# Rotary query columns gathered for all heads, rotary key on two token halves, a state product moved

## The edit

Each head's 96 query columns with a second, exchanged rotary copy become: one chunk per layer with the first rotary halves of all eight heads (128 columns) and the second halves (128 columns), and per round one chunk with the two heads' 64 unrotated columns each, beside that round's `w_uk` and `w_uv`. VectorE rotates all heads in six operations on 128 partitions, with cosine and sine tables that are loaded into `o_conv` during the recurrences (`o_conv` is stored earlier, in the RWKV projections); the SyncE queue then copies each head's 16 + 16 rows into the head's query tile. The rotary key chunk holds its columns once, and its matmuls run on two token halves, into the lower and upper 64 partitions of the bank. In the recurrences the product `y2(i, 0)` goes behind the one that makes `w_t`.

```diff
@@ weight stream
-        rope = [piece for at in (0, 64) for piece in ((0, at, of(COL_KR, ROPE)), (0, at + ROPE, of(COL_KR + half, half)),
-                                                      (0, at + ROPE + half, of(COL_KR, half)))]
+        rope = [(0, 0, of(COL_KR, ROPE)), (0, ROPE, of(COL_KR + half, half)), (0, ROPE + half, of(COL_KR, half))]
...
-                pieces += [(3 * i, 0, w_q[:, :, at:at + QK]), (3 * i, QK, w_q[:, :, at + NOPE + half:at + QK]),
-                           (3 * i, QK + half, w_q[:, :, at + NOPE:at + NOPE + half])]
+        w_rope = w_q.rearrange("p k (h n) -> p k h n", n=QK)[:, :, :, NOPE:]
+        rope = [(3 * part + k, None, w_rope[:, k, :, part * half:(part + 1) * half]) for part in range(2) for k in range(3)]
+        rounds = [[(0, i * NOPE, w_q[:, :, (2 * r + i) * QK:(2 * r + i) * QK + NOPE]) for i in range(2)] +
+                  [(3, 0, w_uk[:, :, r * P:(r + 1) * P]), (5, 0, w_uv[:, :, r * P:(r + 1) * P])] for r in range(HEADS // 2)]
+        return [rope] + rounds
@@ rotary key, in place of multiply() for its chunk
+    def multiply_halves(self, pe, s, n):
+        c = self.first + n
+        self.stream.wait(pe, c)
+        for g, (t0, m) in enumerate(HALF_THIRDS):      # (0, 182), (182, 182), (364, 180)
+            pe.wait_ge(self.emptied, NG * n + g - len(self.banks) + 1)
+            for k in range(KD):
+                for half in range(2):
+                    mm = pe.matmul(self.bank(n, g)[64 * half:64 * half + 64, 0:m], self.stream.w(c, k)[:, 0:64],
+                                   s.u[:, k, half * HALF_T + t0:half * HALF_T + t0 + m], start=(k == 0), stop=(k == KD - 1))
+            mm.then_inc(self.multiplied, 1)
@@ recurrences
                         if m == 2:
                             y1_first(i)
-                        elif m == 16:
-                            if i:
-                                D.wait(pe, ("centred", i - 1))
-                                D.wait(pe, ("state2", i - 1))
-                            y2(i, 0)
...
                     E.done(mm, ("w_t", i))
+                    if i:
+                        D.wait(pe, ("centred", i - 1))
+                        D.wait(pe, ("state2", i - 1))
+                    y2(i, 0)
                     D.wait(pe, ("dv", i))
                     A.wait(pe, ("inv_x32", i))
@@ prompt attention
-    pieces = [("q", x) for x in range(6)] + [("k", 0), ("k", 1), ("v", 0), ("v", 1), ("uk", 0), ("lat", 0)]
-    after_tile = {0: 2, 1: 2, 2: 1, 3: 1, 4: 1, 5: 1, 6: 1, 7: 1, 8: 1, 9: 1}
+    parts = [("rope", x) for x in range(2 * NG)]
+    pieces = [("q", g) for g in range(NG)] + [("k", 0), ("k", 1), ("v", 0), ("v", 1), ("uk", 0), ("lat", 0)]
+    after_tile = {0: 2, 1: 2, 2: 1, 3: 1, 4: 1, 5: 1, 6: 1}
...
+                            sp.dma_start(q_t[r % 2][i][NOPE + x * half:NOPE + (x + 1) * half, :],
+                                         roped_q[x][h * half:(h + 1) * half, :]).then_inc(rope_in[r % 2], 16)
...
-                    if a % 16 < 2:
-                        pe.wait_ge(roped, 6 * r + 3 * (i + 1))
+                    if a % 16 == 0:
+                        pe.wait_ge(rope_in[r % 2], 64 * (r // 2 + 1))
...
+                def rope():
+                    dve.wait_ge(ring_read, slot[(0, "rope", 2 * NG - 1)] + 1)
+                    dve.wait_ge(o_side_out, 16)
+                    for x in range(2):
+                        dve.tensor_tensor(roped_q[x], raw[x], cos, ALU.mult).then_inc(roped, 1)
+                    for x in range(2):
+                        dve.tensor_tensor(raw[x], raw[x], sin, ALU.mult).then_inc(roped, 1)
+                    dve.wait_ge(roped, 4)
+                    dve.tensor_tensor(roped_q[0], roped_q[0], raw[1], ALU.subtract).then_inc(roped, 1)
+                    dve.tensor_tensor(roped_q[1], roped_q[1], raw[0], ALU.add).then_inc(roped, 1)
...
-                for p in pieces:
+                for p in parts + pieces:
                     prologue(0, *p)
```

More of the change, by code:

```diff
@@ L40 @@
 NG = len(THIRDS)
+HALF_T = T // 2
+HALF_THIRDS = [(0, 182), (182, 182), (364, 180)]
 PROMPT_END = SEQ - THIRDS[-1][0]
@@ L125, in constants @@
     parts["rotary"] = rot
+    freq = r % half
+    parts["rope_cos"], parts["rope_sin"] = np.cos(ang)[freq], np.sin(ang)[freq]
     where, col = {}, 0
@@ L185, in setup_shared @@
     sb = lambda name, shape, dt=F32: ctx.enter_context(nc.sbuf_tensor(name, shape, dt))
-    n_tab = sum(w for _, w in table_where.values())
-    s.tables = sb("tables", [P, n_tab])
-    s.tab = {k: s.tables[:, a:a + w] for k, (a, w) in table_where.items()}
+    s.n_tab = table_where["rope_cos"][0]
+    s.tables = sb("tables", [P, s.n_tab])
+    s.tab = {k: s.tables[:, a:a + w] for k, (a, w) in table_where.items() if a < s.n_tab}
     s.page_row = sb("page_row", [P, DEPTH, N_PAGE_GROUPS], I32)
@@ L353, in _ @@
                     ada.load(sp, t)
-                sp.dma_start(s.tables[:, FIRST:], s.tables_dram[:, FIRST:]).then_inc(tables_in, 16)
+                sp.dma_start(s.tables[:, FIRST:], s.tables_dram[:, FIRST:s.n_tab]).then_inc(tables_in, 16)
                 for c in range(s.stream.NW):
@@ L517, in mla @@
         of = lambda col, n: self.rows("w_in", l)[:, :, col:col + n]
-        rope = [piece for at in (0, 64) for piece in ((0, at, of(COL_KR, ROPE)), (0, at + ROPE, of(COL_KR + half, half)),
-                                                      (0, at + ROPE + half, of(COL_KR, half)))]
+        rope = [(0, 0, of(COL_KR, ROPE)), (0, ROPE, of(COL_KR + half, half)), (0, ROPE + half, of(COL_KR, half))]
         return self.w_in(l, COL_QA, 3) + self.w_in(l, COL_KV, 2) + [rope] + self.w_in(l, COL_ZM, 4)
     def attention(self, l):
-        half, chunks = ROPE // 2, []
+        half = ROPE // 2
         w_q, w_uk, w_uv = self.rows("w_q_b", l), self.heads("w_uk", l), self.heads("w_uv", l)
[L525 to L528, removed]
-                pieces += [(3 * i, 0, w_q[:, :, at:at + QK]), (3 * i, QK, w_q[:, :, at + NOPE + half:at + QK]),
-                           (3 * i, QK + half, w_q[:, :, at + NOPE:at + NOPE + half])]
-            chunks += [pieces + [(6, 0, w_uk[:, :, r * P:(r + 1) * P])], [(0, 0, w_uv[:, :, r * P:(r + 1) * P])]]
-        return chunks
+        w_rope = w_q.rearrange("p k (h n) -> p k h n", n=QK)[:, :, :, NOPE:]
[3 more added lines that the diff above has]
+        return [rope] + rounds
     def heads(self, name, l):
@@ L544, in load @@
             for k0, col, src in self.chunks[c]:
-                sp.dma_start(self.ring[:, c % self.NW, k0:k0 + src.shape[1], col:col + src.shape[2]], src).then_inc(self.landed[c % self.NW], 16)
+                if col is None:
+                    dst = self.ring[:, c % self.NW, k0, :].rearrange("p (h n) -> p h n", h=HEADS)
+                else:
+                    dst = self.ring[:, c % self.NW, k0:k0 + src.shape[1], col:col + src.shape[2]]
+                sp.dma_start(dst, src).then_inc(self.landed[c % self.NW], 16)
     def wait(self, pe, c):
@@ L618, in _ @@
                 for n in range(N_CHUNKS):
-                    pr.multiply(pe, s, n)
+                    if n == N_ROPE:
+                        pr.multiply_halves(pe, s, n)
+                    else:
+                        pr.multiply(pe, s, n)
                     if n in (6, 7):
@@ L637, in _ @@
                         elif n == N_ROPE:
-                            pr.empty(act, n, g, kraw[:, t0:t0 + m], ACT.Copy)
+                            h0, m = HALF_THIRDS[g]
+                            act.wait_ge(pr.multiplied, NG * n + g + 1)
+                            for half in range(2):
+                                op = act.activation(kraw[64:128, half * HALF_T + h0:half * HALF_T + h0 + m],
+                                                    pr.bank(n, g)[64 * half:64 * half + 64, 0:m], ACT.Copy)
+                            op.then_inc(pr.emptied, 1)
                         else:
@@ L831, in project_rwkv @@
         turn, back = ph.bank("turn"), ph.bank("back")
-        state_in, stored = ph.sem("state_in"), ph.sem("stored")
+        state_in, stored, conv_out = ph.sem("state_in"), ph.sem("stored"), ph.sem("conv_out")
         pe_s = Steps(ph.sem("pe"), ["state", "back1", "back2"])
@@ L840, in _ @@
                 load_next(sp)
+                sp.dma_start(s.o_side_dram[0:2].rearrange("k p n -> p k n"), s.o_conv).then_inc(conv_out, 16)
                 for n in range(N_CHUNKS - 1):
@@ L847, in _ @@
                 sp.wait_ge(stored, 32)
+                sp.wait_ge(conv_out, 16)
             @block.tensor
@@ L1379, in recurrences @@
         eps_set, rows_turned, rows_kept, stored = (ph.sem(n) for n in ("eps_set", "rows_turned", "rows_kept", "stored"))
+        rope_in = ph.sem("rope_in")
         cur = lambda i: raw[:, :, i * N + 1:i * N + 1 + N]
@@ L1393, in _ @@
                 last = len(gates.jobs) - 1
```

(94 more changed lines are left out.)

## The program it belongs to

```python
c_q = rms_norm(q_a, p['q_norm_g'])                       # 384 wide
q = (c_q @ p['w_q_b']).reshape(B, T, 8, 64 + 32)
q_nope, q_pe = q[..., :64], rope(q[..., 64:], pos)
kpe = rope(k_rope[:, :, None, :], pos)[:, :, 0]          # 32 wide, one for all heads
def rope(x, pos):                                        # half = 16
    x1, x2 = xf[..., :half], xf[..., half:]
    return concatenate([x1 * cos - x2 * sin, x2 * cos + x1 * sin])
# scores: q_lat . ckv + q_pe . kpe; and in the recurrence:
y = einsum('bhij,bhj->bhi', S, r_t)
```

## Where the time went without the edit

| | before |
|---|---|
| median of 3 runs | 3610.1 us |
| the profiled execution's own time | 3604.2 us |
| span of its profile | 3602.4 us |
| TensorE (PE) busy | 3443.8 us, 96% |
| VectorE (DVE) busy | 1630.4 us, 45% |
| ScalarE (ACT) busy | 954.0 us, 26% |
| first layer's recurrences, 390 to 965 us | PE busy 564.74 of 575 us |
| attention prologue, 995 to 1028 us | PE busy 29.29 of 33 us, granted clock 0.83 |
| first attention round, 1028 to 1085 us | PE busy 55.24, DVE 38.11 of 57 us, clock 1.00 |

### One profiled run, no edit

How to read it: one execution, slowest core, us unless ns; L and a number is a source line. 1 busy time by engine, 2 the same in 40 slices (tenths; PEclk the granted TensorE clock), 3 DMA queues, 4 the chain that set the end, 5 groups by cost and what they waited for, 6 DMA issues and landing times. The chain is left out here.

```text
span 3602.4 us, 65587 instructions
## 1 busy us (share of the span) xinstructions
PE 3443.8 (96%) x28471; PEld 2222.4 (62%) x28471; DVE 1630.4 (45%) x2995; ACT 954.0 (26%) x2030; POOL 147.7 (4%) x175
## 2 busy tenths in 40 slices
PE   7999999999989999989989999999999999998997
PEld 4666655666556677755656666656665566776665
DVE  2211044545456777744322010554554677875522
ACT  3210122333244522211122000233332454222201
POOL 1000000000000022100000000000000001220000
PEclk8999999999999899989999999999999998998998
DMA  6111111111120277576011111112113004773521
GB/s 232 35 49 43 35 31 57 55 54 53 53 75 8 100 265 279 188 255 235 20 67 36 49 37 38 43 51 57 52 51 101 16 20 160 272 279 143 193 84 56
DMA packets 256133, 353.85 MB, mean 98 GB/s; under 512 B 53379, under 2 KB 228285, under 8 KB 247526
## 3 DMA queue, kind: packets, MB, share of 16 engines
q1 hardware_dynamic: 222806, 177.34, 16.2%
q0 software_dynamic: 16400, 155.53, 11.6%
q10 hardware_dynamic: 16640, 16.78, 1.4%
HBM read 301.25 MB, written 48.35 MB: 97 GB/s over the span
## 5 line engine op out<-in xcount | busy, mean ns | idle before, releaser
L923 PE MATMUL rwkv_gate_bank<-u,stream_ring 128*128 128x364 f32 (+1 forms) x2304 | 792.6, 485 | 3.0 <-PEq L174 3.0
L923 PEld LDWEIGHTS rwkv_gate_bank<-u,stream_ring 128*128 128x128 f32 x2304 | 415.2, 191 | 221.7 <-issue 12.4
L581 PE MATMUL mla_b<-u,stream_ring 128*128 128x364 f32 (+1 forms) x960 | 297.5, 473 | 20.0 <-PEq L174 20.0
L581 PE MATMUL rwp_b<-u,stream_ring 128*128 128x364 f32 (+1 forms) x864 | 268.3, 473 | 4.9 <-PEq L174 4.9
L581 PEld LDWEIGHTS mla_b<-u,stream_ring 128*128 128x128 f32 x960 | 184.3, 192 | 132.1 <-issue 23.7
L2273 PE MATMUL dec_s_bank<-u,att_q_rows 32*64 32x256 f32 x8192 | 244.9, 386 | 0.0
L581 PE MATMUL conv_b<-u,stream_ring 128*128 128x364 f32 (+1 forms) x768 | 236.5, 469 | 0.0
L581 PEld LDWEIGHTS rwp_b<-u,stream_ring 128*128 128x128 f32 x864 | 165.2, 192 | 105.2 <-issue 9.1
L2660 PE MATMUL out_b<-merged,w_out 128*128 128x364 f32 (+1 forms) x672 | 214.5, 471 | 6.1 <-PEq L174 6.1
L2273 PEld LDWEIGHTS dec_s_bank<-u,att_q_rows 32*64 32x64 f32 x8192 | 190.0, 135 | 36.4 <-issue 11.8
L581 PEld LDWEIGHTS conv_b<-u,stream_ring 128*128 128x128 f32 x768 | 145.1, 190 | 86.2
(11 more groups left out here) (531 smaller groups left out, 4636.5 us busy)
## 6 DMA issues: line engine op xcount, KB each, us to landing
stream_ring<-in_w_in_dram SPq DMA_DIRECT2D x100, 512.0 KB, 4.0
merge_sig<-gates_feature_major SPq DMA_DIRECT2D x16, 1632.0 KB, 10.4
gates_feature_major<-rwkv_gate_stage SPq DMA_DIRECT2D x96, 182.0 KB, 1.9
u<-in_w_ada_dram ACTq DMA_DIRECT2D x16, 1024.0 KB, 13.7
gates_feature_major<-rwkv_gate_stage SPq DMA_DIRECT2D x48, 180.0 KB, 2.0
w_out<-in_w_out_dram SPq DMA_DIRECT2D x14, 512.0 KB, 9.6
start_ada<-in_w_ada_dram SPq DMA_DIRECT2D x6, 1024.0 KB, 11.4
x_feature_major<-o_mla SPq DMA_DIRECT2D x2, 2176.0 KB, 9.5
```

The lines of the kernel that those rows point to most:

```text
L581: mm = pe.matmul(self.banks[j % len(self.banks)][:, 0:m], self.stream.w(c, k), s.u[:, k, t0:t0 + m], start=(k == 0), stop=(k == KD - 1))
L923: mm = pe.matmul(self.banks[j % 2][:, 0:m], self.stream.w(self.first + n, k), self.s.u[:, k, t0:t0 + m], start=(k == 0), stop=(k == KD - 1))
```

## Forecast, written ahead of the run

The prediction took TensorE to set the time where the change acts, busy 55 of 57 us of the first attention round. Sum: 3610.1 - 22 - 15 - 3 + 1, about 3571 us; it predicted 3572 us, range 3560 to 3590.

## Timing with the edit

Run time went down by 1.0%.

The changed kernel takes 3571.28 us (median of 4 runs, 3570.06 to 3574.21) against 3608.94 us for the kernel before (median of 4, 3602.45 to 3612.78). The ratio is 0.9899, 95% interval 0.9886 to 0.9911: 37.7 us saved, 1.0%.

The account below looks back on a forecast made before the run.

Parts of the forecast that it names:

- Queries: Attention prologue and rounds: fewer query matmuls at about 0.61 us each; prologue +5.5, rounds -16.4 us a layer, -22 us in all.
- Rotary key: Rotary key chunk's matmuls, 14.9 us a layer: overlapping half-width tiles take half, -7.4 us a layer, -15 us in all.
- State product: Recurrences: the short product moves to a point where TensorE waits 7.7 us in 14 waits, -3 us.
- The new chain: Attention prologue: VectorE's six rotation passes and the copies to head tiles hide behind TensorE, some 2 us spare; +1 us for slips.

## Afterwards

### Why the prediction was right

The forecast was 3572 us, between 3560 and 3590, and the kernel takes 3571.28 us. The main cause is that TensorE, which was busy nearly all the time where the change acts, has less to stream: in the attention phases it runs 36 fewer float32 matmuls over 360 or 364 columns, each 0.61 us, and the rotary key's matmuls take half the columns in tiles that overlap. Running the unrotated query matmuls of three rounds twice, and nothing else, brought the kernel back to 3602.4 us. (Prompt attention is a prologue, which makes the first two heads' queries, keys and values, and four rounds of two heads with 16 score tiles each; the pieces are the matmuls for the next round that are put between these tiles.)

- **Queries, -22 us forecast, -18.9 us measured.** The forecast priced each matmul at 0.61 us, nine more in the prologue and 27 fewer in the rounds of a layer. The price was right: 27 of them added alone cost 16.5 us a layer. The rounds gave 15.7 of the forecast 16.4 us a layer, but by two things that it left out and that partly cancel. TensorE idled 3.3 us more, with new waits of 1.5 us for ScalarE's evictions of the query pieces, which are now two half-height copies in place of one, and of 1.3 us for those of the key pieces, which were two copies before as well. And its granted clock was 0.83 in the first 10 us of the rounds where it had been 0.66, which is worth about 1.7 us a layer by that difference, an estimate. As far as the forecast goes, that part is luck. The prologue grew by 6.3 us instead of 5.5; its first 18 matmuls took 13.7 us against 12.8 before, at a granted clock of 0.91 against 0.93 over the prologue.
- **A step that the forecast passed over.** It counted TensorE alone in the rounds. But the fewer pieces now end at the seventh score tile instead of the tenth, so the last tiles of the filled stretch have nothing to cover VectorE. With 18 operations of the rotation's size put back at the old tiles the rounds grew by 6.8 us a layer; at the first six tiles (from the second on) by 4.1 us, nearly all of it behind the last one. A single operation ahead of a tile without a piece cost nothing where the tile before it held none, which points to such operations in a row as what TensorE waits for. That the change took VectorE's rotations out of the rounds is therefore needed for 6.8 of the 15.7 us a layer, if they would have stayed at those tiles. The forecast was right here because the change happened to do both.
- **Rotary key, -15 us forecast, -13.9 us measured.** The forecast took half of the key's time, on the ground that half-width tiles overlap as the small tiles of the decode scores do, and they do: with the two token halves run one after the other instead of by turns, the key's matmuls took 24.3 us in place of 15.2 and the kernel 3583.0 us. Before, at full width, they took 28.8 us. Within one half the records started 154 ns apart, half of the 302 to 306 ns at full width, so half the columns alone gain nothing; the 4.5 us between 28.8 and 24.3 come from the places where one half follows the other, with four records of each in pairs. The Trainium skill, page "TensorE: Matmul & The Clock Gate", section "Why this matters for your kernels", says that matmuls narrower than the array run at the same time when each lands in its own column group. By that rule the trace agrees: 79 ns a record by turns, 154 ns within one half.
- **State product, -3 us forecast, -3.5 us measured.** The forecast moved it to a point where TensorE waits. TensorE's wait for the copied inverse fell from 7.7 to 3.2 us over both layers; with the product put back it was 7.7 us again and the recurrences 1.9 us longer a layer, in one run.
- **The new chain, +1 us for slips.** The rotation and the copies of its rows to the heads were to hide behind TensorE's other work of the prologue. They fell as laid out: six VectorE passes of about 1.3 us, eight copies issued in 5.3 us, and no wait of TensorE for them before the first scores. The packets of the rotary weights, the table load and the store added no wait of TensorE either.
- **How near it was.** The stages named above give 36.3 us in one pair of profiles, the medians 37.7 us. The kernel before varies by some 10 us from run to run, so agreement within 1 us is partly luck. That each stage came within 3.1 us is less so, though by the same estimate about 3.4 us of the queries' 18.9 are the clock's.

### What to carry to other kernels

When one engine is busy throughout, count its removed work at the price of the same shape in the trace, stage by stage; here that came within 3.1 us in each stage. Filler work also hides other engines: when it is shortened, look at which tiles lose their cover, and take side work out of the tiles ahead of those, above all where it stands in several tiles in a row. Two half-width matmuls that write different halves of a bank should alternate, instruction by instruction.

### What the runs showed of the hardware

Two half-width float32 tiles of 182 columns take 79 ns a record by turns (15.2 us for 192). With eight matmuls of one half behind eight of the other a record takes 127 ns on average (24.3 us): 154 ns within a half, and four records of each half in pairs where they meet. A full-width record of 364 columns takes 300 ns (28.8 us for 96). In these pairs the records do not start in the order of the program: a bank takes 32 of them, but the one that raises the first bank's semaphore is the 35th to start, at 139.81 us, so three records for the next bank began before it.

The time of one and the same kernel goes with the granted clock: with the queries run twice, ten runs lay between 3598.72 us at a mean granted clock of 0.974 and 3610.38 us at 0.969.
